# A decoder layer on eight cores: paired square roots in the recurrent mixer, shifted norm chunks, and an output projection that begins inside the last mixer step

**Trace summary.** How to read it: one execution, slowest core, us unless ns; L and a number is a source line. 1 busy time by engine, 2 the same in 40 slices (tenths; PEclk the granted TensorE clock), 3 DMA queues, 4 the chain that set the end, 5 groups by cost and what they waited for, 6 DMA issues and landing times.

```text
span 3146.2 us, 36806 instructions; the slowest of 8 cores (3135.4 to 3146.2 us)
## 1 busy us (share of the span) xinstructions
PE 2925.3 (93%) x13952; PEld 1347.6 (43%) x13952; DVE 1255.3 (40%) x1703; ACT 955.1 (30%) x1134; POOL 138.0 (4%) x253
## 2 busy tenths in 40 slices
PE   5888998988899999999999987988899999999995
PEld 2444554444344444444443433444344444444442
DVE  2774664477511111111126484576411111111137
ACT  4874453276410100100113474365410100100114
POOL 1100000000000000000000000000000000000000
PEclk8989998999999999999999998999999999999998
DMA  9997777513254434434448634315254434444422
GB/s 155 152 171 131 132 132 139 144 68 93 55 107 81 80 69 79 81 72 76 81 70 146 149 65 108 105 57 116 42 97 79 81 70 78 81 73 75 81 41 107
DMA packets 75850, 300.40 MB, mean 95 GB/s; under 512 B 10784, under 2 KB 26272, under 8 KB 46752
## 3 DMA queue, kind: packets, MB, share of 16 engines
q0 software_dynamic: 48400, 255.97, 44.5%
q1 hardware_dynamic: 27280, 42.08, 4.4%
HBM read 503.64 MB, written 25.17 MB: 168 GB/s over the span
## 4 chain that ended last, share of the span: by engine, by line
PE 75%; DVE 8%; ACT 7%; issue 6%; DMA 3%; DVEq 0%; POOL 0%; ACTq 0%; POOLq 0%
PE pd L461 46%; PE pd L494 10%; PE pd L449 8%; PE pd L701 3%; DVE G L1192 2%; PE pd L478 2%; PE pd L522 2%; ACT xb L904 2%; DMA ring<-w_in 1%; DVE G L1193 1%; ACT xf L901 1%; DVE xf L1058 1%; ACT tb L924 1%; PE pd L535 1%; DMA ring<-w_ff 1%
## 5 line engine op out<-in xcount | busy, mean ns | idle before, releaser
L461 PE MATMUL pd<-xb,ring 128*128 128x512 bf16 x3584 | 775.2, 379 | 0.1
L461 PE MATMUL pd<-tb,ring 128*128 128x512 bf16 x3072 | 664.0, 379 | 0.0
L957 ACT ACTIVATE G<-pd 128x1024 f32<-128x1024 f32 (+1 forms) x152 | 134.7, 887 | 1348.6 <-PE pd L461 1275.6
L461 PEld LDWEIGHTS pd<-xb,ring 128*128 128x128 bf16 x3584 | 350.6, 98 | 422.9 <-issue 0.4
L461 PEld LDWEIGHTS pd<-tb,ring 128*128 128x128 bf16 x3072 | 300.6, 98 | 362.5
L1255 DVE TENSOR_TENSOR tb<-G 128x1024 bf16<-128x1024 f32 (+1 forms) x152 | 160.3, 1057 | 705.0 <-ACT G L957 705.0
L494 PE MATMUL pd<-tb,ring 128*128 128x512 bf16 x1792 | 399.7, 381 | 8.7 <-DMA ring<-w_ff 8.6
L449 PE MATMUL pd<-xb,ring 128*128 128x512 bf16 x1536 | 358.7, 386 | 34.9 <-DMA ring<-w_in 22.8
L1140 DVE TENSOR_TENSOR xf<-xf,pd 128x512 f32<-128x512 f32 (+1 forms) x128 | 122.1, 954 | 474.5 <-PE pd L461 359.4
L494 PEld LDWEIGHTS pd<-tb,ring 128*128 128x128 bf16 x1792 | 175.0, 98 | 222.5 <-issue 15.0
L1138 DVE SCALAR_TENSOR_TENSOR xf<-xf,pd 128x512 f32<-128x512 f32 (+1 forms) x160 | 126.3, 792 | 315.2 <-PE pd L461 179.7
(11 more groups left out here) (116 smaller groups left out, 1893.3 us busy)
## 6 DMA issues: line engine op xcount, KB each, us to landing
ring<-w_ff POOLq DMA_DIRECT2D x128, 1024.0 KB, 8.4
ring<-w_in POOLq DMA_DIRECT2D x26, 1024.0 KB, 10.6
ring<-w_out POOLq DMA_DIRECT2D x16, 1024.0 KB, 10.3
xf<-xT SPq DMA_DIRECT2D x32, 512.0 KB, 13.7
ring<-ns POOLq DMA_DIRECT2D x16, 1024.0 KB, 5.3
outT<-xf SPq DMA_DIRECT2D x64, 256.0 KB, 5.0
ring<-w_k POOLq DMA_DIRECT2D x8, 1024.0 KB, 16.4
ring<-w_q POOLq DMA_DIRECT2D x8, 1024.0 KB, 13.4
```

The costliest lines, as they stand in the source:

```text
L461: ins = e.matmul(PD[b][:, tt * 512:(tt + 1) * 512], lhsT=ring[:, s, k * BW + off:k * BW + off + 128], rhs=src[:, k, tt * 512:(tt + 1) * 51 ...
L957: e.activation(out=out, in_=b, func=AF.Relu).then_inc(a_relu, 1)
```

**Timings so far.**

| | before |
|---|---|
| runs shown, median (lowest, highest) | 3147.12 us (3146.15, 3438.87), 3 runs |
| profiled execution | 3147.82 us |
| its span on the slowest core (core 7) | 3146.2 us |
| spans of the eight cores | 3135.4 to 3146.2 us |
| mean granted TensorE clock, by core | 0.975 to 0.980 |
| busy, TensorE / VectorE / ScalarE | 2925.3 / 1255.3 / 955.1 us |

**Task.**

```
proj = x @ w_in                              # 2048 -> 1024 pool | 1024 lru | 1024 gate
pool: mean over the last 2/4/8/16 tokens minus the token; per-group linear map; scale
xc = conv4(u_lru)                            # causal, per channel
r = sigmoid(xc @ w_a + b_a); i = sigmoid(xc @ w_x + b_x)        # 8 heads of 128
a = exp(-8*r*softplus(-lam)); mult = sqrt(1 - a*a)              # mult = 1 at position 0
h_t = a_t*h_(t-1) + mult_t*(i_t*xc_t)        # scan over time
y = concat(pool, h * gelu(u_gate)) @ w_out
x = LN(alpha*x + y)
q = x @ w_q; k = mem @ w_k; v = mem @ w_v; 4 heads of 512       # cross-attention
x = LN(alpha*x + softmax(q k^T / sqrt(512)) v @ w_o)
x = LN(alpha*x + relu(x @ w_ff1)^2 @ w_ff2)                     # hidden 8192
```

**Change tried.** Four things change. No matmul, activation, VectorE operation or transfer is added or removed.

- **Roots in pairs.** ScalarE takes the square roots of heads step-1 and step together, in odd steps. A root is written over the input gate's tile, so it waits for VectorE's product of line 1087 (new semaphore `d_in`). VectorE's products with the root and its scans become `scan_in` and `scan_out`: those of an even head run in the next step (odd) behind that step's convolution and gate product, those of an odd head at the head of the next even step, before its convolution. In the last step both stand at the end. The scan's result now lies over the tile of the decay.
- **Input gate.** In steps with a gate or pool projection its matmul is issued after the second quarter of that projection, not after the first.
- **Last step and output projection.** `last_step` takes the place of the loop's turn for the last head: all remaining fold units first, then 12 of 16 input chunks of groups 0 and 1, the recurrence gate, and the pool's last linear maps and the input gate between parts of groups 2 and 3. `out_first` does the first 12 chunks of groups 4 to 7, then the last four chunks of all eight. Groups use the PSUM pairs in the order 0, 3, 2, 1.
- **Chunks and squares.** In `attention`, `normal` and `scale` of two chunks no longer come before the first maxima; chunk 3i comes between maxima and normalise (expo and turned), chunks 3i+1 and 3i+2 after it. At the MLP entry VectorE squares half-group n-1 after the two normals of turn n.

```diff
+WB = (0, 3, 2, 1)
+def out_order(p):
+    ys = [8 + head(p, i) for i in range(24 - 16 * p - 8, 24 - 16 * p)]
+    return [6, 7, 4, 5, 2, 3] + ys[:6] + [0, 1] + ys[6:]
+def out_bank(n):
+    return 2 * WB[n // 2] + n % 2
 # tensor_program
-            def proj4(p, order, chunk):
...
+            def out_part(p, i, n0, n1):
+                if n0 == 0:
+                    ready(WB[i])
+                for n in range(n0, n1):
+                    k = out_order(p)[n]
+                    mixed(p, k)
+                    for tt in range(2):
+                        o = k * BW + (i % 2) * 128
+                        ins = e.matmul(bank(out_bank(2 * i + tt)), lhsT=ring[:, RING["out", p, i // 2][0], o:o + 128],
+                                       rhs=tb[:, k, tt * 512:(tt + 1) * 512], start=(n == 0), stop=(n == KC - 1))
+                        if n == KC - 1:
+                            ins.then_inc(m_out, 1)
+            def last_step(p, i):
+                _, base, _ = chain(p)
+                block("out", p, 0)
+                out_part(p, 0, 0, 12)
+                e.wait_ge(a_bq, base + i + 1)
+                ready(2)
+                lru_gate(wa, 2, base + i, head(p, i), m_ga, a_ta)
+                out_part(p, 1, 0, 4)
+                lru_gate(wx, pd_gx(p, i), base + i, head(p, i), m_gx, a_ti)
+                out_part(p, 1, 4, 8)
+                pool_linear(p, 3, 0)
+                pool_linear(p, 3, 1)
+                out_part(p, 1, 8, 12)
+                pool_linear(p, 3, 2)
+                pool_linear(p, 3, 3)
+            def out_first(p):
+                block("out", p, 1)
+                out_part(p, 2, 0, 12)
+                out_part(p, 3, 0, 12)
+                for n in range(12, KC):
+                    for i in range(4):
+                        out_part(p, i, n, n + 1)
                 for n in range(8):
-                    release_bank(n, d_res, r_no(p, 0, n) + 1)
+                    release_bank(out_bank(n), d_res, r_no(p, 0, n) + 1)
...
-                            if h == 0 and q == 0 and 0 <= i < n:
+                            if h == 0 and q == 1 and 0 <= i < n:
                                 lru_gate(wx, pd_gx(p, i), base + i, head(p, i), m_gx, a_ti)
 # scalar_program, lru
                         if i >= 2:
-                            e.wait_ge(d_y, i - 1)
+                            e.wait_ge(a_mult, i - 1)
...
-                        e.wait_ge(a_exp2, i + 1)
-                        e.activation(out=s_tha(ti), in_=s_tha(ti), func=AF.Sqrt, bias=1.0,
-                                     scale=-1.0).then_inc(a_mult, 1)
+                        for i2 in range(i - 1, i + 1) if step % 2 else ():
+                            e.wait_ge(a_exp2, i2 + 1)
+                            e.wait_ge(d_in, i2 + 1)
+                            e.activation(out=s_thi(i2 % 2), in_=s_tha(i2 % 2), func=AF.Sqrt, bias=1.0,
+                                         scale=-1.0).then_inc(a_mult, 1)
 # scalar_program, attention
-                scale(p, li, lh, 0, 2)
-                for i in range(3):
+                for i in range(4):
                     expo(i0 + i)
-                    scale(p, li, lh, 3 * i + 2, 3 * i + 4)
+                    scale(p, li, lh, 3 * i, 3 * i + 1)
                     turned(i0 + i)
-                    scale(p, li, lh, 3 * i + 4, 3 * i + 5)
+                    scale(p, li, lh, 3 * i + 1, 3 * i + 3)
 # vector_program, lru
+                    if step > 0 and step % 2 == 0:
+                        scan_in(p, step - 1)
+                        scan_out(p, step - 1)
...
+                    if step > 0 and step % 2:
+                        scan_in(p, step - 1)
...
+                    if step > 0 and step % 2:
+                        scan_out(p, step - 1)
...
+                    if step + 1 == n:
+                        scan_in(p, step)
+                        scan_out(p, step)
 # vector_program, attention
-                normal(p, li, lh, 0, 2)
                 for i in range(4):
                     maxima(i0 + i)
-                    normal(p, li, lh, 3 * i + 2, 3 * i + 3)
+                    normal(p, li, lh, 3 * i, 3 * i + 1)
                     normalise(i0 + i)
-                    if i < 3:
-                        normal(p, li, lh, 3 * i + 3, 3 * i + 5)
+                    normal(p, li, lh, 3 * i + 1, 3 * i + 3)
 # vector_program, MLP entry
-                for n in range(24):
-                    h, j = divmod(n, 12)
+                for n in range(25):
                     if n < 8:
                         normal(p, 1, 1, 2 * n, 2 * n + 2)
-                    squared(f_no(p, 0, n), tb[:, j, h * 512:(h + 1) * 512], gh(3, n % 2))
+                    if n:
+                        h, j = divmod(n - 1, 12)
+                        squared(f_no(p, 0, n - 1), tb[:, j, h * 512:(h + 1) * 512], gh(3, (n - 1) % 2))
```

More of the change, by code:

```diff
@@ L463, in proj, with mixed @@
                 return ins
-            def proj4(p, order, chunk):
[L468 to L474, removed]
-                    for i in range(4):
[L476 to L482, removed]
+            def mixed(p, k):
+                if k < 8:
+                    e.wait_ge(a_py, 16 * p + 4 * (3 - k // 2) + 4)
+                else:
+                    e.wait_ge(d_y, NPRE + 8 * p + (JORD.index(k - 8) if p == 0 else k - 8) + 1)
@@ L601, in lru @@
                     i = step + 1
+                    if i == n - 1:
+                        for t, u in kv[4:]:
+                            kv_group(t, u)
+                        last_step(p, i)
+                        continue
                     if 0 <= i < n:
@@ L1045, in pool_half, with scan_in, scan_out @@
                 kv_out(groups, 2 * h + 1)
+            def scan_in(p, step):
+                n, base, off = chain(p)
+                i, k, ti = base + step, step % 3, step % 2
+                e.wait_ge(a_mult, i + 1)
+                if p == 0 and step < 8:
+                    e.memset(s_thi(ti, 1), 1.0).then_inc(d_rst, 1)
+                    e.wait_ge(d_rst, step + 1)
+                elif p == 0 and step >= off:
+                    e.tensor_scalar(out=s_thi(ti, 1), in0=s_thi(ti, 1), scalar1=col(pp, C_FLAG),
+                                    scalar2=col(pp, C_OMF), op0=ALU.mult, op1=ALU.add).then_inc(d_rst, 1)
+                    e.wait_ge(d_rst, 8 + step - off + 1)
+                e.wait_ge(d_in, i + 1)
+                e.scalar_tensor_tensor(out=s_xc(k), in0=s_xc(k), scalar=0.5, in1=s_thi(ti),
+                                       op0=ALU.mult, op1=ALU.mult).then_inc(d_bt, 1)
+            def scan_out(p, step):
+                n, base, off = chain(p)
+                i, j, k, ti = base + step, head(p, step), step % 3, step % 2
+                e.wait_ge(a_exp, i + 1)
+                e.wait_ge(d_bt, i + 1)
+                after(d_step.up(e.tensor_tensor_scan(out=s_a(ti), data0=s_a(ti), data1=s_xc(k),
+                                                     initial=car_h[:, j:j + 1], op0=ALU.mult, op1=ALU.add)))
+                if p == 0 and 8 <= step < 16:
+                    ins = e.tensor_scalar(out=car_h[:, j:j + 1], in0=s_a(ti)[:, T - 1:T],
+                                          scalar1=col(pp, C_FLAG), scalar2=None, op0=ALU.mult)
+                else:
+                    ins = e.tensor_copy(out=car_h[:, j:j + 1], in_=s_a(ti)[:, T - 1:T])
+                if step >= off:
+                    after(d_step.up(ins))
+                    e.wait_ge(a_gate, 8 * p + step - off + 1)
+                    ins = e.tensor_tensor(out=tb[:, 8 + j, :], in0=s_a(ti), in1=tb[:, 8 + j, :], op=ALU.mult)
+                ins.then_inc(d_y, 1)
             def lru(p):
@@ L1084, in lru @@
                     if 0 <= step:
-                        i, j, k, ti = base + step, head(p, step), step % 3, step % 2
+                        i, k, ti = base + step, step % 3, step % 2
                         e.wait_ge(a_ti, i + 1)
-                        after(d_step.up(e.scalar_tensor_tensor(out=s_xc(k), in0=s_thi(ti), scalar=1.0, in1=s_xc(k),
-                                                               op0=ALU.add, op1=ALU.mult)))
+                        e.scalar_tensor_tensor(out=s_xc(k), in0=s_thi(ti), scalar=1.0, in1=s_xc(k),
+                                               op0=ALU.add, op1=ALU.mult).then_inc(d_in, 1)
                     if r < 0:
```

56 lines of the change are left out of this document (12 added, 44 removed).

**After the run.** Faster: a run takes 1.6% less time than it did.

The changed kernel takes 3097.2 us in the median of four executions (3092.5 the fastest), the kernel before 3146.6 in the median of four. The ratio is 0.984, with a 95% interval of 0.982 to 0.986: 49 us or 1.6% faster, where 3080 and 68 us were forecast. Most medians here, these two as well, hold one disturbed execution, in which cores of one die or of both ran at a lower clock and took longer; the ratios and the tables leave such executions out, and of the profile of `best` they use only the undisturbed die, cores 0 to 3. The profiled execution took 3095.5 us, its slowest core (7) 3094.0 against 3146.2 before.

The account below looks back on a forecast made before the run. The prediction took TensorE's standstills as the bound. MLP entry and attention give 48 us over two passes, the second mixer with its tail 21, the first mixer loses 1: 68 off 3147.8 gives 3080, range 3068 to 3101.

Parts of the forecast that it names:

- case 1: Whole kernel: the forecast itself comes true, with a time of 3068 to 3090 us; chance 0.60.
- MLP entry, 13.4 a pass: MLP entry: squares one behind end the matmuls' wait for relu, half-groups 3.45 us apart; 13.4 us gained a pass.
- Attention, 10.6 a pass: Attention: reordered norm chunks shorten TensorE's waits for VectorE, and matmuls regain clock; 10.6 us gained a pass.
- Second mixer up to the last step, 8: Second mixer: the later input gate covers the tanh wait; TensorE reaches the last step at 1903.0 instead of 1911.
- five cast waits: Second mixer: waits for the bf16 cast, 0.5 to 2.2 us each, 4.7 together, against 3.1 before.
- Eight groups end 27.6 earlier: Second output projection: early groups in the last step let the eight groups end near 1936 instead of 1963.6.
- Tail of the second pass, 6 lost: After the eight groups: the residual waits for x; tenth group 21.2 us earlier, 6 less than matmuls alone would give.
- rival 3: Second projection: early groups gain nothing, last head or x loads late, only 8 us kept; 3093 us, chance 0.12.
- First mixer, 1 lost: First mixer: warm-up loses 6, a copy wait returns 4.3, main steps lose 3, tenth group gains 4; 1 us lost.
- Rival 2: Mixers: pairing roots costs more, every pair at a heavy one's price, some 20 us more; 3100 us, chance 0.18.
- Rival 5: Mixers: root's wait for the product closes a loop in all 16 pairs; slower, 3176 at 6 us a pair; chance 0.02.
- The table loads: First mixer's warm-up: at the skill page's 2.66 us a switch, seven pairs would give some 10 us more, time 3070.

Follow-up runs that it names:

- best: Changed kernel with early x loads, input gate behind the first quarter in the first mixer, and the fold's fifth-unit copy before the convolution's taps: ratio 0.972, fastest 3056.8 us.
- early_no_last: Changed kernel with x loads issued early and the last step, bank order and eight output groups as before the change: median 3088.5 us, ratio 0.980.
- x_early: Changed kernel with SyncE loading six free x chunks after the last convolution, one behind the last head but one, the rest behind the last: median 3075.1 us, ratio 0.976.
- no_last: Changed kernel with the last step, bank order and eight output groups as before the change, x loads left as changed: median 3088.6 us, ratio 0.981.

**Why the prediction was right and wrong.**

The time, 3097.2, lies in the range (3068 to 3101) and 17 us above the point, outside case 1 (3068 to 3090, chance 0.60). The chance of 0.58 for more than 2% went to an outcome that did not come. By stages of core 7 the change gave 52.2 us and not 68: MLP 24.2 of 26.8, attention 17.8 of 21.2, second mixer with its tail 14.0 of 21.2, first mixer 3.9 lost instead of 1. None of the four came out above its forecast on this core. Step by step:

- **MLP entry, 13.4 a pass: held.** No wait for relu is left and TensorE runs the half-groups without a pause (51.0 of 51 us busy where it was 41.2): 13.5 and 14.5 in the medians. Core 7 got only 10.6 in the second pass; there a wait for a w_ff block grew from 1.2 to 2.9, a cover that was not asked about.
- **Attention, 10.6 a pass: the mechanism held, its terms were too large.** In the first pass the waits fell from 12.3 to 5.4 (L747 3.5, L722 1.9), against 4.8 forecast; the last turn's chain waits 1.76. The clock gave back 1 to 2 us there and not 3.2. The second pass, which the forecast took to be like the first, had only 11.0 of such waits before and has 5.7 now; there the clock gave back some 3.5. In all 7.8 and 8.7 (8.8 and 9.0 on core 7).
- **Second mixer up to the last step, 8: the number held, its cause did not.** It took 7.5 less. The forecast credited the moved gate with all of it. With the joint roots in place the gate is worth 1.1 (127.7 against 126.6); without the roots the gate alone gives 7.9 (134.1 against 126.2). Either edit hides the same wait, and only one can be paid for it. The five cast waits were forecast at 4.7 and measure 4.9.
- **Eight groups end 27.6 earlier: held** (7.5 + 19.3 = 26.8 on core 7). Without the joint roots it is 24.5 in the medians, without the last step 16 to 17. (The forecast's "96 at full rate" should be 80; its sum of 140 matmuls is right.)
- **Tail of the second pass, 6 lost: this step failed.** It cost 12.8 on core 7 (9.3 in the median). The landing times of the earlier trace rows were taken over, though there the loads of x had 20 us to themselves. The step even named GpSimd's two w_out loads and asked only whether their users would wait, not what they would take from the loads beside them. The first residual waits for x and not for TensorE, as foreseen, but TensorE idles with it. In the first pass the same tail was put at nothing, and grew by 11.8 on core 7. This is the mechanism of rival 3. Its price, all but 8 us of the second mixer's gain lost, did not come: 14.0 was kept. But the last step's own 10 us in the second pass are all but gone (9.3 taken back), and with the first pass counted it cost some 8 us.
- **First mixer, 1 lost: close on core 7 (3.9), by errors that cancel; 7.3 in the medians.** The tenth group starts 1.7 later than the earlier trace rows and not 3 to 4 earlier. Pairs: 1.7 lost in the warm-up were forecast (6 less 4.3). With the gate in place, the mixer with joint roots is 5.2 faster than before (445.1 against 450.3), and even with the gate moved they give 7.1. The moved gate was put at 3 us in the main steps, through the right copy; it costs 12.8. The copy was sized 1.1 us late and is 2.6 late. The forecast moved the gate by a quarter (1.7 us); a fold's unit of 1.03 moved ahead of it as well.
- **Rival 2** (pairs cost more) fell: they gain in the first mixer and in both blocks of eight groups. **Rival 5** needed 4.3 us lost a pair, and a pair gains. That the time lies between rivals 3 and 2 says nothing for rival 2.

**The table loads.** In the changed kernel's warm-up ScalarE goes from exponential to root and on:

```profile
119.28 1.24 ACT L893 ACTIVATE xf<-xf,dpar 128x1024 f32<-128x1024 f32 x1
120.41 1.23 ACT L895 ACTIVATE xf<-xf,dpar 128x1024 f32<-128x1024 f32 x1
121.66 1.28 ACT L900 ACT_TABLE_LOAD   x1
122.95 1.06 ACT L900 ACTIVATE xf<-xf 128x1024 f32<-128x1024 f32 x1
```

Two exponentials start 1.13 us apart; with a load between, the next operation starts 2.54 behind, so a switch costs 1.41. The Trainium skill (ScalarE: Activation LUTs, "What ACT_TABLE_LOAD costs") counts a drain of 1.38 beside the load's 1.28, 2.66 a switch by that page; the trace does not agree. The forecast's figure by that page counts one switch saved a pair; two are saved (core 7's trace has 72 loads before and 40 after). The joint roots as a whole brought 13 us at the end, 0.4 for each of the 32 loads; no run parts the loads from the new order of the scans.

What stays open: why the pairs' warm-up came out better than laid out operation by operation, why the wait for the fold's stores hits one core of each pair, and why the MLP of the first pass is some 4 us shorter in both kernels without the new last step (956.2 and 954.6), where the waits for w_ff are shorter (3.5 us in early_no_last against 6.2 in x_early, on core 3).

**What to carry to other kernels.**

When an edit pulls work forward over a transfer, lay the transfer's neighbours on the same DMA engines out beside it, and ask first whether its target is free earlier; here six of sixteen chunks were, and the order of waits on SyncE was worth 22 us. When two edits hide the same wait, price each with the other in place. When some cores show a wait that others lack, compare like cores before pricing an edit by the slowest. A matmul moved later in TensorE's order delays not only its reader but all that VectorE has queued behind that reader's result, in order.

**What the runs showed of the hardware.**

Sixteen loads of 0.5 MB that had the queues to themselves for 20 us landed in 13.5 us (median), at 277 GB/s over the first 24 us; with 2 MB on GpSimd's queue from 1.5 us on they took 23.2, at 191 GB/s. The busy share was nearly the same, 0.91 and 0.88, so here it did not tell what the DMA engines moved. And cores that do the same work lie further apart where TensorE waits for transfers: 11 us between the fastest and the slowest before, 27 in the changed kernel, 13 with the early loads, but 21 in no_last, whose tails wait for nothing and whose cores part by the stores of the fold, one of each pair of cores waiting 7 to 13 us for them.
